# Encoder layer on eight cores: the second half of block three's MLP moved beside block four's front, with three borrowed slab buffers

## The diff under test

The schedule's list is cut otherwise at its end. `block_beats` falls into `front_beats` (projections, output projection, norms, memory attention), `f1_beats` and `f2_beats`. In the attention of block 3 only block 2's front and `f1` are spread; block 2's 32 `f2` units are taken out, and are merged one by one into the front of block 3. Two blocks are then live at once, so block 3 gets buffers that the attention has finished with: its residual in `fkT`, its gain row in `ckT`, its temporaries in `fv`; three more slab buffers lie in `qz`, `cv` and `y32`, from the end of attention on. A slab goes to the buffer that comes free first. PSUM banks are now taken by the least recently used of a list per phase; in the last phase `f2` has banks 0 to 3 and the rest 4 to 7.

```diff
+BANKS = {"middle": {"L": (0, 1, 2, 3), "S": (4, 5), "F": (0, 1, 2, 3)},
+         "last": {"L": (4, 5, 6, 7), "S": (4, 5), "F": (0, 1, 2, 3)}}
...
-    for I in range(-1, NSB):
+    for I in range(-1, NSB - 1):
         J = I + 1
...
+        beats = [(0.0, [u]) for u in first] + front_beats(I)
+        if I >= 0:
+            beats += f1_beats(I) + (f2_beats(I) if J < NSB - 1 else [])
...
         seq += merge(slots, beats[head:])
         tail = [[("fo", I, 3)] if I >= 0 else []] + later
-    return seq + tail[0]
+
+    I = NSB - 1
+    rest = [(1.0, units) for units in tail[1:]]
+    for w, units in front_beats(I):
+        rest.append((0.5 if units[-1][0] == "op" else 1.5 if w == 0.6 else 0.6, units))
+    seq += [("phase", "last")] + merge([(units, 0) for _, units in f2_beats(I - 1)], rest) + tail[0]
+    for _, units in f1_beats(I) + f2_beats(I):
+        seq += units
+    return seq + [("fo", I, 3)]
...
-    for i, key in enumerate(slabs):
-        end = slab_end[slabs[i - NW]] if i >= NW else None
-        loads.append((at[end] if end else -1, len(loads), key, end))
+    done = ("pe_pv", (NSB - 1, "chk", 3) + attn_items(NSB - 1, "chk")[-1])
+    free = [(-1, b, None, 0) for b in range(NW)] + [(at[done], NW + b, done, 0) for b in range(2)]
+    done = ("dv_gd", (NSB - 1, "chk", 3))
+    free.append((at[done], NW + 2, done, 0))
+    for key in slabs:
+        here, b, end, cnt = min(free)
+        free.remove((here, b, end, cnt))
+        slab_at[key] = (b, cnt + 1)
+        loads.append((here, len(loads), key, end))
+        free.append((at[slab_end[key]], b, slab_end[key], cnt + 1))
...
+    xres_last = fkT[:].rearrange("p a b -> p (a b)").bitcast(F32).rearrange("p (t q) -> p t q", t=4)
+    gbc_last = ckT[:].rearrange("p a b -> p (a b)").bitcast(F32)[:, 0:D]
+    wsl += [qz[:], cv[:].rearrange("p a m e d -> p (a m e d)")[:, 0:4096].rearrange("p (k n) -> p k n", n=512),
+            y32[:].rearrange("p a b -> p (a b)").bitcast(BF16).rearrange("p (k n) -> p k n", n=512)]
```

More of the change, by code:

```diff
@@ L17 @@
 NW = 3
-RINGS = {"L": (0, 4), "S": (4, 2)}
+BANKS = {"middle": {"L": (0, 1, 2, 3), "S": (4, 5), "F": (0, 1, 2, 3)},
+         "last": {"L": (4, 5, 6, 7), "S": (4, 5), "F": (0, 1, 2, 3)}}
 GROUPS = [("fq", 0), ("fk", 512), ("fv", 1024), ("cq", 1544), ("ck", 2056), ("cv", 2568)]
@@ L126, in site_beats, with front_beats @@
     return [(0.6, b) for b in beats]
-def block_beats(I):
+def front_beats(I):
     J = I + 1
@@ L155, in block_beats, with f1_beats @@
     beats += [(0.8, [("mp", I, hd)]) for hd in range(1, 4)]
-    beats += site_beats(I, "mem", "ff", fill["cv"])
+    return beats + site_beats(I, "mem", "ff", fill["cv"])
+def f1_beats(I):
+    beats = []
     for f in range(32):
@@ L163, in block_beats, with f2_beats @@
         beats.append((1.15, units + [("f1", I, f)]))
+    return beats
+def f2_beats(I):
+    beats = []
     for half in range(2):
@@ L197, in schedule @@
     tail = []
-    for I in range(-1, NSB):
+    for I in range(-1, NSB - 1):
         J = I + 1
[L200 to L214, removed]
+        fq, fk, fv = [[("pj", J, name, c) for c in range(4)] for name in ("fq", "fk", "fv")]
+        if J == 0:
+            first = [("fg", J), fq[0], fq[1], ("cs", J), fq[2], fq[3]] + fk[0:2] + [("bi", J)] + fk[2:4] + fv
+        elif J == 1:
+            first = fq + [("bi", J)]
+        else:
+            first = [("fg", J), fq[0], fq[1], ("cs", J), fq[2], fq[3], fk[0], fk[1], ("bi", J), fk[2], fk[3]]
+        slots, later = attention(J)
+        beats = [(0.0, [u]) for u in first] + front_beats(I)
+        if I >= 0:
+            beats += f1_beats(I) + (f2_beats(I) if J < NSB - 1 else [])
         for at, units in zip((1, 2, 6, 8, 10), tail):
@@ L220, in schedule @@
         tail = [[("fo", I, 3)] if I >= 0 else []] + later
-    return seq + tail[0]
+    I = NSB - 1
[6 more added lines that the diff above has]
+    return seq + [("fo", I, 3)]
 def tables(seq):
     n, top = {}, {}
-    bank, bank_before, rings = {}, {}, {k: [] for k in RINGS}
+    bank, bank_before, used, last_done = {}, {}, [-1] * 8, [None] * 8
+    phase = "middle"
     tmp, tmp_before, tmps = {}, {}, {}
-    slabs, slab_no, slab_end, wcq_at = [], {}, {}, {}
+    slabs, slab_at, slab_end = [], {}, {}
     xn_no = {}
@@ L239, in sits @@
     def sits(label, done, ring="L"):
[L240 to L244, removed]
+        b = min(BANKS[phase][ring], key=lambda x: used[x])
+        bank[label], bank_before[label] = b, last_done[b]
+        used[b], last_done[b] = len(bank), done
     def holds(kind, size, label, done):
@@ L252, in slab @@
     def slab(key, done):
-        if key not in slab_no:
-            slab_no[key] = len(slabs)
+        if key not in slabs:
             slabs.append(key)
@@ L259, in tables @@
         k = u[0]
-        if k == "xa":
+        if k == "phase":
+            phase = u[1]
+            last_done[6] = last_done[7] = ("dv_nr", (NSB - 1, "chk", 3))
+        elif k == "xa":
             xn_no[u[1:]] = len(xn_no)
@@ L349, in tables @@
             if kg == 0:
-                sits(("f2", I, half, t), ("dv_fg", (I, half, t)))
+                sits(("f2", I, half, t), ("dv_fg", (I, half, t)), "F")
             if kg == 3:
@@ L370, in tables @@
     return dict(n=n, names=sorted(top), bank=bank, bank_before=bank_before, tmp=tmp, tmp_before=tmp_before, loads=loads,
-                slab_no=slab_no, xn_no=xn_no, ev=ev)
+                slab_at=slab_at, xn_no=xn_no, ev=ev)
 class Once:
@@ L390, in build @@
     T = tables(SEQ)
-    n, tmp_of, slab_no = T["n"], T["tmp"], T["slab_no"]
+    n, tmp_of, slab_at = T["n"], T["tmp"], T["slab_at"]
     def din(name, shape):
@@ L447, in build @@
     biasI = sb("biasI", [128, 16, 8], F32)
-    wsl = [sb(f"wsl{i}", [128, 8, 512], BF16) for i in range(NW)]
+    wsl = [sb(f"wsl{i}", [128, 8, 512], BF16)[:] for i in range(NW)]
     xres = sb("xres", [128, 4, D], F32)
@@ L464, in build, with slots_of, mem_pt, mem_rd @@
     bank = [es.enter_context(nc.psum_tensor(f"bank{i}", [128, 512], F32)) for i in range(8)]
-    mem_pt = [[arena[:, 2 * hd + mt, :] for mt in range(2)] for hd in range(4)]
+    fv_slots = fv[:].rearrange("p a m e d -> p (a m e d)").rearrange("p (k n) -> p k n", n=512)
+    def slots_of(I, slot, cnt):
+        return (fv_slots if I == NSB - 1 else arena)[:, slot:slot + cnt, :].rearrange("p a b -> p (a b)")
+    def mem_pt(I, hd, mt):
+        return slots_of(I, 2 * hd + mt, 1)
+    def mem_rd(u):
+        return slots_of(u[1], 8 + 2 * tmp_of[u], 2).bitcast(F32)
+    def op_tmp(u):
+        return slots_of(u[1], 12 + 2 * tmp_of[u], 2).bitcast(F32)
+    def xnp(site, I, t):
+        return slots_of(0 if site == "mix" else I, 20 + 2 * (T["xn_no"][site, I, t] % 2), 2)
     def arena_f32(slot, cnt):
         return arena[:, slot:slot + cnt, :].rearrange("p a b -> p (a b)").bitcast(F32)
-    mem_rd = [arena_f32(8 + 2 * i, 2) for i in range(2)]
-    op_tmp = [arena_f32(12 + 2 * i, 2) for i in range(4)]
-    xnp = [arena[:, 20 + 2 * i:22 + 2 * i, :].rearrange("p a b -> p (a b)") for i in range(2)]
     xstage = [arena_f32(24 + 4 * i, 4) for i in range(2)]
     xfirst = [arena_f32(4 * i, 4) for i in range(4)]
+    xres_last = fkT[:].rearrange("p a b -> p (a b)").bitcast(F32).rearrange("p (t q) -> p t q", t=4)
+    gbc_last = ckT[:].rearrange("p a b -> p (a b)").bitcast(F32)[:, 0:D]
+    wsl += [qz[:], cv[:].rearrange("p a m e d -> p (a m e d)")[:, 0:4096].rearrange("p (k n) -> p k n", n=512),
+            y32[:].rearrange("p a b -> p (a b)").bitcast(BF16).rearrange("p (k n) -> p k n", n=512)]
     xresf = xres[:].rearrange("p a b -> p (a b)")
@@ L482, in build @@
     yT = hT
-    h2T = [actT[(I + 2) % 3] for I in range(NSB)]
+    h2T = [actT[(I + 2) % 3] for I in range(NSB - 1)] + [actT[1]]
     qT = hT
@@ L495, in build @@
           "RT", "xf0", "xf1", "xf2", "xf3", "mem0", "mem1", "xs0", "xs1", "xr0", "xr1", "xr2", "xr3", "st0", "st1", "st2", "st3",
-          "w0", "w1", "w2"]}
+          "w0", "w1", "w2", "w3", "w4", "w5", "gbc_last"]}
     def bank_of(label):
@@ L520, in slab_src, with gain_row, xr @@
         return wview(w)[:, :, key[-1] * 512:(key[-1] + 1) * 512]
-    GBC_NO = {(I, site): 3 * I + i + 1 for I in range(NSB) for i, site in enumerate(("mix", "mem", "ff"))}
+    def gain_row(I, site):
+        i = ("mix", "mem", "ff").index(site)
+        if I < NSB - 1:
+            return gbc, d["gbc"], 16 * (3 * I + i + 1)
+        return (gbc, d["gbc"], 16 * (3 * I + 1)) if site == "ff" else (gbc_last, d["gbc_last"], 16 * (i + 1))
+    def xr(I, t):
+        return (xres_last if I == NSB - 1 else xres)[:, t, :]
     def xs_no(J, t):
@@ L530, in slab_buf @@
     def slab_buf(key):
-        return wsl[slab_no[key] % NW]
+        return wsl[slab_at[key][0]]
     def slab_sem(key):
-        return d[f"w{slab_no[key] % NW}"], 16 * (slab_no[key] // NW + 1)
+        return d[f"w{slab_at[key][0]}"], 16 * slab_at[key][1]
     def k_ready(I, kind, m):
@@ L559, in tr @@
```

(60 more changed lines are left out.)

## The computation

```python
# x (8, 2048, 1024) f32, mem (8, 256, 1024) f32; one layer
h = rmsnorm(x, g_mix_pre);  proj = h @ w_in                   # 1024 -> 3080
y_fox = forgetting_attention(fq, fk, fv, f_logit)             # 8 heads x 64, causal, decay bias
y_chk = chunked_relpos_attention(cq, ck, cv, rel_bias)        # 8 heads x 64, band of 9 chunks of 64
y = concat([rmsnorm(y_fox, g_fox_out), rmsnorm(y_chk, g_chk_out)])
x = x + rmsnorm(y @ w_out, g_mix_post)
h = rmsnorm(x, g_mem_pre);  mem_n = rmsnorm(mem, g_mem_kv)
x = x + rmsnorm(memory_cross_attention(h, mem_n, w_mq, w_mk, w_mv, w_mo), g_mem_post)
h = rmsnorm(x, g_ff_pre)
y = square(relu(h @ w_ff1)) @ w_ff2                           # 1024 -> 4096 -> 1024
x = x + rmsnorm(y, g_ff_post)
```

## Where the time went without the edit

| what | value |
|---|---|
| time, median of 3 runs | 1314.5 us (1312.22 to 1344.97) |
| the profiled execution's own time | 1308.62 us |
| its span, slowest core (all cores 1290.4 to 1307.1) | 1307.1 us |
| TensorE busy, share of the span | 1125.3 us, 86% |
| ScalarE / VectorE busy | 655.1 / 583.6 us |
| mean granted TensorE clock of the cores | 0.946 to 0.954 |
| scores of block 3, `fox` part, last one starts | 980.4 us |
| scores of block 3, `chk` part, first and last start | 982.4 and 1073.8 us |

### Profiler output for the unedited kernel

The page is one execution under the profiler, slowest core; times in us unless marked ns, Lnnn a source line. Parts: engine busy times, 40 slices in busy tenths (PEclk is TensorE's granted clock), DMA queues, the critical chain, the costliest instruction groups (busy, mean ns, idle before and its releaser), DMA issues.

```text
span 1307.1 us, 18862 instructions; the slowest of 8 cores (1290.4 to 1307.1 us)
## 1 busy us (share of the span) xinstructions
PE 1125.3 (86%) x5552; PEld 525.2 (40%) x5552; DVE 583.6 (45%) x1157; ACT 655.1 (50%) x1416; POOL 111.6 (9%) x131
## 2 busy tenths in 40 slices
PE   2967786988999987999999988999999996778996
PEld 1423342434444443444444443434444442323442
DVE  4355434556552254555552253636324335463402
ACT  2354634465764335576774435576665544252301
POOL 1000001001101100000111000101000000100110
PEclk9978888999999989999999989999999997898998
DMA  9955575928968896929777896928764676637994
GB/s 187 151 140 73 122 104 75 144 41 128 145 100 119 125 247 95 148 34 167 118 97 113 127 200 107 146 40 127 99 99 70 105 111 183 113 59 119 156 155 108
DMA packets 146897, 156.75 MB, mean 120 GB/s; under 512 B 22768, under 2 KB 138736, under 8 KB 146672
## 3 DMA queue, kind: packets, MB, share of 16 engines
q0 software_dynamic: 131184, 121.82, 65.5%
q1 hardware_dynamic: 15616, 33.72, 8.3%
HBM read 268.96 MB, written 8.39 MB: 212 GB/s over the span
## 4 chain that ended last, share of the span: by engine, by line
PE 62%; ACT 12%; DMA 9%; issue 8%; DVE 8%; ACTq 0%; DVEq 0%; POOL 0%; SPq 0%; POOLq 0%
PE bank L553 61%; DMA wsl<-w_out 3%; DMA wsl<-w_in 3%; ACT pt L818 3%; ACT arena L763 2%; PE bank L563 1%; ACT junk L849 1%; DMA wsl<-w_ff 1%; DVE xres L1080 1%; DVE pt L1038 1%; ACT rd L826 1%; ACT rd L825 1%; DVE arena L942 1%; DVE xres L1117 1%; ACT rd L828 1%
## 5 line engine op out<-in xcount | busy, mean ns | idle before, releaser
L553 PE MATMUL bank<-actT,wsl 128*128 128x512 bf16 (+1 forms) x1760 | 417.1, 388 | 8.5 <-DMA wsl<-w_ff 3.6
L553 PEld LDWEIGHTS bank<-actT,wsl 128*128 128x128 bf16 x1760 | 175.1, 101 | 213.1 <-issue 35.3
L553 PE MATMUL bank<-wsl,arena 128*128 128x512 bf16 x1024 | 235.2, 383 | 0.1
L818 ACT ACTIVATE pt<-bank,biasI 128x512 bf16<-128x512 f32 (+3 forms) x320 | 181.8, 619 | 94.4 <-PE bank L553 89.9
L553 PE MATMUL bank<-wsl,actT 128*128 128x512 bf16 x800 | 201.4, 403 | 22.4 <-DMA wsl<-w_out 15.2
L1096 DVE TENSOR_TENSOR arena<-f32p 128x512 bf16<-128x512 f32 x128 | 88.3, 691 | 146.7 <-ACT f32p L881 146.6
L818 ACT ACTIVATE pt<-bank,cch 128x512 bf16<-128x512 f32 (+1 forms) x224 | 105.7, 523 | 94.6 <-PE bank L553 94.6
L553 PEld LDWEIGHTS bank<-wsl,arena 128*128 128x128 bf16 x1024 | 99.8, 98 | 113.4 <-issue 3.6
L881 ACT ACTIVATE f32p<-bank 128x512 f32<-128x512 f32 x128 | 76.2, 597 | 113.2 <-PE bank L553 111.9
L553 PEld LDWEIGHTS bank<-wsl,actT 128*128 128x128 bf16 x800 | 80.7, 103 | 125.1 <-issue 48.9
L553 PE MATMUL bank<-pt,fv 128*128 128x512 bf16 (+3 forms) x320 | 89.0, 352 | 22.0 <-DVE pt L1038 17.1
(11 more groups left out here) (98 smaller groups left out, 936.0 us busy)
## 6 DMA issues: line engine op xcount, KB each, us to landing
wsl<-w_ff POOLq DMA_DIRECT2D x64, 1024.0 KB, 10.2
wsl<-w_in POOLq DMA_DIRECT2D x21, 1024.0 KB, 12.6
arena<-x SPq DMA_DIRECT2D x16, 512.0 KB, 7.7
xres<-x SPq DMA_DIRECT2D x16, 512.0 KB, 9.7
wsl<-w_out POOLq DMA_DIRECT2D x8, 1024.0 KB, 13.9
wsl<-w_mq POOLq DMA_DIRECT2D x8, 1024.0 KB, 12.1
wsl<-w_mo POOLq DMA_DIRECT2D x8, 1024.0 KB, 9.3
out<-xres SPq DMA_DIRECT2D x16, 512.0 KB, 5.3
```

What stands on the lines that cost most here:

```text
L553: inst = eng.matmul(out, lhsT=l, rhs=r, start=(first and i == 0), stop=(last and i == len(pairs) - 1))
L818: eng.activation(out=ptile[tmp_of[u[1:]]][:, n0:n1], in_=bank_of(u)[:, n0:n1], func=AF.Exp, bias=bias, scale=1.0).then_inc(s["ac_ex"], 1)
```

## Forecast, written ahead of the run

TensorE was taken to bound block 3's attention, and chains of norms the front behind it. Minus 27 in attention, plus 30 and minus 8 behind it, minus 5 in the last MLP: about minus 10, forecast 1303 us, range 1280 to 1324.

## Timing with the edit

The edit saved 0.75% of the run time.

| | before | after |
|---|---|---|
| time, median (4 runs each) | 1313.47 us (1312.22 to 1344.97) | 1302.59 us (1300.85 to 1304.12) |
| ratio after / before, 95% interval | | 0.9925 [0.9906, 0.9944] |
| spans of the cores | 1290.4 to 1307.1 us | 1283.3 to 1300.9 us |
| TensorE busy on the slowest core | 1125.3 us | 1120.5 us |

The change saves 0.75%, some 10 us (the ratio leaves out one slow run of the kernel before, of 1344.97 us). Core 3's span went from 1307.1 to 1295.9 us.

A forecast was written before the change was run, and what follows sets the result against it.

The forecast's parts named there:

- within 2%: Whole kernel: time after the change within 2% of the time before, chance 0.70.
- plus 30 us: Stretch behind block 3's attention: 98 us before becomes 128 us, as the moved matmuls fill the waits.
- minus 8: End of block 3's attention: the drain of about 10 us before 1087 us is covered, saving 8 us.
- 59 us less work: Block 3's attention: 32 units of the second MLP matrix leave it, 235.2/4 = 59 us of matmuls.
- 25 us of new waits: Block 3's attention: about 20 more slots follow another with nothing between, 1.26 us each as in the opening.
- 7 us for a lower clock: Block 3's attention: some fall of the clock, which was 0.80 in the opening, adds 7 us.
- minus 27: Block 3's attention in all: minus 59 for work, plus 25 for waits, plus 7 for the clock.
- the way to a slower kernel: Thinned attention drops to clock 0.80, its 150 us of matmuls stretch by 30 us: 1335 us; over 2% slower, chance 0.08.
- the forecast of a full clock: Block 3's front: at full clock its own matmuls need about 62 us, against a granted 0.83 to 0.92 before.
- the slabs would not bound: Stretch behind attention: its 14 slabs find the DMA half idle (share 0.50), so they should not bound it.
- Minus 5 us: Last MLP: begins with more slabs ready and at full clock, saving 5 us.

## Afterwards

### Why the prediction was right in its time, and which terms missed

The prediction gave 1303 us (1280 to 1324), within 2% as the likeliest case; measured were 1302.59 us, a ratio of 0.9925 [0.9906, 0.9944] to the kernel before. Its terms add up to minus 10 us, which from the 1314.5 us that it started from gives 1304.5 us, so a match this close is chance. The main cause is a trade: the 32 units of block 2's second MLP matrix, 55 us of dense matmuls, fill waits in the front of block 3 that nothing filled before, and leave behind them waits in the attention that they filled before. As means over the eight cores of one execution each, attention took 27 us less (288.0 to 261.2), the stretch behind it 21 us more (107.8 to 128.5) and the last MLP 3 us less; the two kernels' whole times differ by some 10 us.

- **What the filling is worth.** The prediction held that the moved matmuls would fill the waits of the norm chains and let the front run at full clock, for plus 30 us and, with the last waits of attention covered, minus 8: 22 us net. It was 22.4 us on core 3 (108.1 to 130.5) and 20.7 us as a mean over the cores. TensorE's idle time there fell from 32.6 to 10.7 us on core 3, and the granted clock rose from 0.82 to 0.96. With the same units run in one go ahead of the front instead of between its pieces, the kernel took 1333.9 us, a ratio of 1.0186 to the kernel before: eight waits for the normed rows came back (21.3 us in all) and so did the low clock, 0.84. So it is the interleaving, not the buffers or the earlier loads alone, that brings the gain.

- **What it gives back in attention.** Forecast were 59 us less work, 25 us of new waits, because 20 more of the 96 slots follow another slot with nothing between, and 7 us for a lower clock: minus 27. Measured were minus 26.8 us as a mean over the cores (minus 32 on core 3), from other parts. The work was set too high: the 59 us come from a mean over the whole span, and run in one go the 256 matmuls took 55.4 us. The new waits were set about right in their size, with 22 us more waiting for exponentials (12.8 to 34.8 us on core 3), which is 1.1 us for each of the 20 slots and not the 1.26 us taken from the opening of the kernel; but some 6 us of other waits of TensorE went away beside them, so its idle time rose by 16 us on core 3 and by 17 us as a mean. With each first-matrix unit cut in two, so that filler stands between nearly all slots and the work stays the same, the waits for exponentials fell to 22.2 us, attention on core 3 from 259.5 to 249.9 us, and the ratio to before from 0.9925 to 0.9849. That shows the mechanism, and that 10 us hang on the spacing, with what the clock of the `chk` part, the second part of attention, regained by it (0.92 to 0.95).

- **The clock in attention.** The prediction took a fall at 7 us, and saw in a deep one (0.80, as in the opening) the way to a slower kernel, 1335 us. The fall came, and its size was about right. In the `chk` part of the attention the granted clock was 0.99 before and 0.92 after, as means over the cores. What that costs shows among the cores of one kernel. Before the change, five cores at 1.00 took 92.2 to 92.3 us for this part and the two at 0.96 took 95.4 and 95.6 us; after it, four cores at 0.94 took 84.7 to 86.0 us and four at 0.89 or 0.90 took 87.9 to 89.9 us. TensorE's idle time in this part was the same on all cores of a kernel (8.5 to 9.0 us before, 19.7 to 20.5 us after), so the difference lies in the pace of its work. That is 0.8 to 0.9 us for each 0.01, so about 6 us for the fall, an estimate from these times. On core 3 alone nearly nothing of it shows (0.96 to 0.94 in this part, 0.98 and 0.98 over the whole attention). The deep fall did not come, with TensorE idle for 20 of 87 us in this part.

- **The busy time that no term covered.** On core 3 TensorE's busy time in attention fell by 48 us (269.5 to 221.5) and not by 59. Of the 11 us, 4 are the price of the moved units above. About 5 us more are an estimate: a matmul of 512 columns counts 0.379 us of busy time, but in a row they follow each other every 0.216 us, so each new break adds 0.16 us, and the product with the values waits 48 times instead of 20. The rest, 2 to 3 us, is near the 2 us that core 3's lower clock in the `chk` part (0.96 to 0.94) costs at the rate above. No run was made to test this split.

- **The clock in the front.** Here the forecast of a full clock held nearly: 0.96, a mean over the two levels of 2.4 and 1.2 GHz, against 0.82 before. The rows with the low clock are those with idle time: 0.84 in the front run by itself, where TensorE was busy 70.6 of 100 us, and 0.96 in the merged stretch, busy 119.3 of 130. The Trainium skill, "TensorE: Matmul & The Clock Gate", section "What's actually happening", says that the low clock is the default and that activity of the engine releases it. The trace agrees, in the front, where idle time fell and the clock rose from 0.82 to 0.96, and in the `chk` part of attention, where idle time rose and the clock fell from 0.99 to 0.92.

- **The slabs.** That the slabs would not bound, since the DMA was half idle, was right in its outcome and thin in its reason. The share of the DMA went from 0.62 to 1.03 in the stretch behind attention and TensorE still waited only 3.9 us for a slab. But with the three borrowed buffers left unused the kernel took 1342.7 us, a ratio of 1.0248, with 26.3 us of waits for slabs on core 3 (32.4 us on the slowest core) at a DMA share of 0.65. What merging two streams of weights needs is room for slabs, not only bandwidth: while two slabs of an output projection stay live, the other stream has one buffer left.

- **The last MLP.** Minus 5 us was forecast, for more slabs ready and a full clock. As a mean over the cores it went from 121.0 to 118.3 us, about half of that, and neither reason is shown: on core 3 the clock was 0.97 in both and TensorE waited for no slab there before. The gain stood in the kernel with the finer filler too (118.5 us), and was gone when the units were run in one go or when only half of them were moved (121.1 us both). Where it comes from stays open.

- **How far moving pays.** With only half the units moved the ratio is 0.9912 [0.9889, 0.9936], the same gain as with all within the intervals. As means over the cores the first 16 units took 20.7 us from attention and added 9.0 us behind it, the second 16 took 6.1 and added 11.7 us.

### What to carry to other kernels

Dense work that fills waits in one stage can't be moved for free: count how many of the pieces it stood between will now follow each other directly, and price each with the wait that such a pair shows in the trace. The first units moved bring most, as they leave fewer waits behind (here 7 us of new waits for exponentials with the first half, 15 us with the second); stop where a further unit leaves as much waiting as it fills, or cut the filler finer, which here was worth 10 us at the same work. When two streams of weights are merged, give each its own buffers: a DMA share with room says nothing about places to load into. And read the clock on all cores: core 3, followed here for its stages, had a low clock in one part before the change, and by itself it hides a fall that the other cores show.

### What the runs showed of the hardware

Slabs that took twice as long from issue to landing cost almost nothing. With six buffers the slabs of the stretch behind attention took a median of 19.0 us from issue to landing for `w_ff` and 23.4 us for `w_mq`, against 8.4 and 10.8 us before (the issues of that stretch, source, count, KB, us), after the change first:

```profile
wsl<-w_ff POOLq DMA_DIRECT2D x7, 1024.0 KB, 19.0
...
wsl<-w_mq POOLq DMA_DIRECT2D x2, 1024.0 KB, 23.4
```

```profile
wsl<-w_ff POOLq DMA_DIRECT2D x3, 1024.0 KB, 8.4
wsl<-w_mq POOLq DMA_DIRECT2D x2, 1024.0 KB, 10.8
```

The packets of the slabs' queue took 97.1% of the DMA engines' time in this stretch, against 47.6% before, so the slabs probably stood in line behind each other; that was not tested. TensorE still waited for them only 3.9 us in all.

A stretch with waits pays twice, since its matmuls are slower too. The 64 transposes of the front took 252 ns each before the change, at a clock of 0.82 in the stretch, and 230 ns after it, at 0.96 (groups of core 3 from 1078 to 1186 us, then from 1048 to 1178 us):

```profile
L563 PE MATMUL bank<-cbf,arena 128*128 128x128 bf16 x64 | 6.1, 252 | 21.8 <-DVE arena L942 21.8
```

```profile
L613 PE MATMUL bank<-cbf,fv 128*128 128x128 bf16 x64 | 5.3, 230 | 3.0 <-DVE fv L993 3.0
```

The eight cores run the same program and were not granted the same clock. In the `chk` part of the attention it was 0.96 on two cores of the kernel before, 0.98 on one and 1.00 on the other five. A difference of a few hundredths between two kernels on one core can thus be that of the core and the execution.
